# Moving two of four weight slots by 224 bytes and a region of SBUF by 512

**Profiler page.** The page is one execution under the profiler, slowest core; times in us unless marked ns, Lnnn a source line. Parts: engine busy times, 40 slices in busy tenths (PEclk is TensorE's granted clock), DMA queues, the critical chain, the costliest instruction groups (busy, mean ns, idle before and its releaser), DMA issues.

```text
span 2103.9 us, 41240 instructions
## 1 busy us (share of the span) xinstructions
PE 2074.6 (99%) x17698; PEld 2045.1 (97%) x17698; DVE 1570.1 (75%) x2256; ACT 1030.8 (49%) x1339; POOL 15.4 (1%) x23
## 2 busy tenths in 40 slices
PE   8999999999999999998999999999999999999998
PEld 8999999999999999998999999999999999999998
DVE  7988788688687888778756786777866676666656
ACT  6444444444445566654567566544444344344443
POOL 1000000000000000000000000000000000000000
PEclk9999999999999999999999999999999999999999
DMA  7898888889675788658654745579866656666663
GB/s 268 298 343 283 293 304 305 276 286 325 220 253 163 263 284 284 219 176 309 208 153 129 194 150 184 176 230 322 298 190 182 190 181 192 189 181 191 188 184 120
DMA packets 248749, 483.01 MB, mean 230 GB/s; under 512 B 26347, under 2 KB 59735, under 8 KB 248311
## 3 DMA queue, kind: packets, MB, share of 16 engines
q1 hardware_dynamic: 247807, 480.16, 70.2%
q0 software_dynamic: 528, 0.15, 0.0%
q10 hardware_dynamic: 232, 0.06, 0.0%
HBM read 478.17 MB, written 8.44 MB: 231 GB/s over the span
## 4 chain that ended last, share of the span: by engine, by line
PE 97%; DMA 1%; DVE 1%; ACT 1%; issue 0%; POOL 0%; SPq 0%; DVEq 0%; ACTq 0%; POOLq 0%
PE acc L1930 91%; PE side L1930 3%; PE sums L1930 2%; PE sums L2205 1%; DMA mod_raw<-in_w_mod 1%; DMA vec_rows<-in_b_q_norm_g 0%; DVE w_lo L1205 0%; PE sums L2013 0%; ACT w_hi L637 0%; POOL vec_rows L611 0%; DVE mod_raw L1193 0%; POOL vec_rows L607 0%; ACT silu_row L732 0%; PE side L2529 0%; ACT m_prob L922 0%
## 5 line engine op out<-in xcount | busy, mean ns | idle before, releaser
L1205 DVE TENSOR_TENSOR w_lo<-raw,w_hi 128x1024 fp32r<-128x1024 f32 x681 | 831.1, 1229 | 431.2 <-ACT w_hi L637 423.2
L637 ACT ACTIVATE w_hi<-raw 128x1024 fp32r<-128x1024 f32 x681 | 718.2, 1059 | 850.5 <-PE acc L1930 749.3
L1930 PE MATMUL acc<-h_hi,w_hi 128*128 128x256 f32 x3600 | 863.4, 282 | 12.1 <-DVE xT L1335 7.3
L1930 PE MATMUL acc<-h_lo,w_hi 128*128 128x256 f32 x3600 | 855.2, 280 | 0.0
L1930 PEld LDWEIGHTS acc<-h_hi,w_hi 128*128 128x128 f32 x3600 | 680.7, 190 | 22.9 <-issue 14.5
L1930 PEld LDWEIGHTS acc<-h_lo,w_hi 128*128 128x128 f32 x3600 | 679.8, 189 | 0.1
L1930 PE MATMUL acc<-h_hi,w_lo 128*128 128x256 f32 x3600 | 493.4, 280 | 0.2 <-DVE w_lo L1205 0.2
L1930 PEld LDWEIGHTS acc<-h_hi,w_lo 128*128 128x128 f32 x3600 | 452.0, 189 | 0.4 <-DVE w_lo L1205 0.4
L1193 DVE SCALAR_TENSOR_TENSOR mod_raw<-mod_raw,silu_row 128x1024 f32<-128x1024 f32 x192 | 234.2, 1220 | 11.7 <-DMA mod_raw<-in_w_mod 11.7
L1930 PE MATMUL acc<-f_hi,w_hi 128*128 128x256 f32 x704 | 169.8, 281 | 0.0
L1930 PE MATMUL acc<-f_lo,w_hi 128*128 128x256 f32 x704 | 169.7, 281 | 0.0
(11 more groups left out here) (338 smaller groups left out, 2107.4 us busy)
## 6 DMA issues: line engine op xcount, KB each, us to landing
mod_raw<-in_w_mod SPq DMA_DIRECT2D x192, 512.0 KB, 6.3
raw<-in_w_up SPq DMA_DIRECT2D x176, 512.0 KB, 3.9
raw<-in_a_w_in SPq DMA_DIRECT2D x128, 512.0 KB, 5.0
raw<-in_w_down SPq DMA_DIRECT2D x88, 512.0 KB, 4.3
raw<-in_a_w_out SPq DMA_DIRECT2D x64, 512.0 KB, 5.6
raw<-in_w_in SPq DMA_DIRECT2D x52, 512.0 KB, 3.8
raw<-in_b_w_in SPq DMA_DIRECT2D x40, 512.0 KB, 5.4
raw<-in_a_w_group SPq DMA_DIRECT2D x32, 512.0 KB, 5.5
```

The source lines that it names most:

```text
L637: last = act.activation(w_hi[s][:, :], raw[s][:, :], ACT.Copy)
L1205: last = dve.tensor_tensor(w_lo[s][:, :], raw[s][:, :], f32(w_hi[s][:, :]), ALU.subtract)
L1930: return pe.matmul(o, lhsT, rhs, start=start, stop=stop, skip_group_check=True)
```

**Timings so far.**

- time before, median of 2 runs: 2091.08 us (2077.44 to 2104.72)
- the profiled execution: 2105.69 us, span 2103.9 us
- TensorE products busy (17698): 2074.6 us, 99% of the span
- TensorE weight loads busy, beside the products: 2045.1 us, 97%
- VectorE busy: 1570.1 us, 75%
- ScalarE busy: 1030.8 us, 49%
- read from HBM: 478.17 MB, 231 GB/s over the span
- mean granted TensorE clock: 0.992

**Computes.**

```python
def pool_mixer_layer(x, norm_g, w_in, w_group, scale, w_out):
    h = rmsnorm(x, norm_g)
    proj = h @ w_in                       # 2048 x 8192
    ...
    y = jnp.einsum('bsgc,gcd->bsgd', pooled, w_group).reshape(B, S, W_A) * scale
    y = y * jax.nn.silu(gate)
    return x + y @ w_out                  # 4096 x 2048
...
def conv_ffn(h, w_up, conv_w, conv_b, w_down):
    u, g = jnp.split(h @ w_up, 2, axis=-1)     # 2048 x 11264
    ...
    return (jax.nn.silu(u) * g) @ w_down       # 5632 x 2048
```

**Patch.** The third and fourth slots of `w_hi` and of `w_lo` get 224 bytes more of offset, the block of `w_lo` slots begins 256 bytes later, and `MID` moves up by 512 bytes. In all, the slots `w_hi` c and d move by 224 bytes, `w_lo` a and b by 256, `w_lo` c and d by 480; `w_hi` a and b stay. The slots get letters in their names instead of numbers.

```diff
-LOW, MOD_AT, W_AT, MID, H_AT, FAR = 16512, 73824, 82048, 114880, 148288, 181056
+LOW, MOD_AT, W_AT, MID, H_AT, FAR = 16512, 73824, 82048, 115392, 148288, 181056
+W_PAD = (0, 0, 224, 224)
...
-        ring = home(W_AT, MID)
-        w_hi = [ring(f"w_hi{s}", [P, SLAB], F32R) for s in range(RING)]
-        w_lo = [ring(f"w_lo{s}", [P, SLAB], F32R) for s in range(RING)]
+        def w_slot_at(part, s):
+
+            at = W_AT + part * (16384 + 256) + s * 4096 + W_PAD[s]
+            return home(at, MID)
+
+        w_hi = [w_slot_at(0, s)(f"w_hi_{'abcd'[s]}", [P, SLAB], F32R) for s in range(RING)]
+        w_lo = [w_slot_at(1, s)(f"w_lo_{'abcd'[s]}", [P, SLAB], F32R) for s in range(RING)]
```

**Estimate beforehand.** The prediction took TensorE's products to bound the kernel nearly everywhere the weight slots are used. It summed 0 us from instructions, 0 from waits and a few us of drift to 2089 us, range 2066 to 2110 us.

**Effect.** The edit cost 1.4% of the run time.

The kernel takes 2112.73 us in the median (2110.86 to 2126.98, 11 runs), beside 2090.72 us before (2076.14 to 2128.83, 10 runs); the ratio is 1.0143, with a 95% interval of 1.0095 to 1.0192. It is slower, by about 1.4%. This ratio is one of means, and leaves out the two longest executions of before (2127.75 and 2128.83 us), which lie over 1.5% above its fastest; with them it is 1.0104. The profiled execution took 2111.18 us, with a span of 2109.4 us; that of before happened to be a long one, 2105.69 us, so the spans of the two traces differ by 5.5 us only.

The account below looks back on a forecast made before the run.

Parts of the forecast that it names:

- TensorE bounds the kernel: Nearly everywhere the weight slots are used: TensorE is 97% of the chain of waits, busy 2074.6 of 2103.9 us.
- nothing but its pitch could count: Products on TensorE: no instruction, byte or wait changes, 0 us from each, so only the products' pitch could matter.
- the splits: Splitting a slab: 1.06 us on ScalarE, 1.23 on VectorE, against 2.8 us of products; some ns either way end no wait.
- the one from the two rates to the cause: Products at 112.6 ns around 300 us, 117.1 around 1550, same slots and clock; so neither addresses nor traffic seemed the cause.
- a few us of drift: Pitch of the TensorE products: the only nonzero term in the sum, beside 0 us from instructions and 0 from waits.
- The counter-argument: SBUF collision spread to the first 630 us by new offsets: 4% longer there, about 25 us, 2116 us; no separate chance.
- The range of 2066 to 2110 us: Whole kernel: range around the forecast, justified by earlier runs lying between 2077 and 2105 us.
- The forecast of 2089 us: Whole kernel: predicted time after the change, with 0 us from instructions and waits and a few us of drift.
- that the change would stay within 2%: Whole kernel: chance 0.90, beside 0.07 for faster by over 2% and 0.03 for slower by over 2%.

**Why the prediction was wrong.**

The main cause: the change leaves the third and fourth weight slots 224 bytes off the place they had relative to the activations, and each product whose weights lie there takes up 118.3 ns of the stream, from its start to the next one's, and not 113.3. With those 224 bytes taken back alone, the kernel took 2100.01 us, beside 2104.08 us for the kernel before in the same group of runs (ratio 0.9995, interval 0.9938 to 1.0053), and all four slots ran at 113.3 to 113.4 ns; with all four slots moved, and not two, it took 2145.59 us, with 118.3 ns in all four.

- That TensorE bounds the kernel, and that nothing but its pitch could count, was right. TensorE idles for 29.3 us of the span before (2103.9 - 2074.6) and 29.2 us after (2109.4 - 2080.2), and the splits take the same 1.06 and 1.22 us.
- The step that failed is the one from the two rates to the cause: "Both stretches cycle through the same four slots, ... so neither the slots' addresses nor the traffic looks like the cause", and with it the term of "a few us of drift". The two stretches of the trace before, 444 and 427 products in 50 us, showed that the rate can change while the addresses stay. They could not show that the rate stays when the addresses change. The term was 32.6 us between two executions in which the unmoved slots run at the fast rate in the early and the late stretch (spans of 2076.8 us with the 224 bytes taken back, and of 2109.4 us after).
- The counter-argument named a collision in SBUF that would make the first 630 us run at the slow rate, 2116 us in all. The size was near to what came, but where it would be lost was not: half of the products are slow in the early and in the late stretch alike, and the other half stay at 113.3 to 113.5 ns in both, where the execution traced of before ran late at 117.8 ns in all four slots.
- What the place of a slot has to be compared with was shown by moving the activations h, in traces from 50 to 530 us. With neither moved, products with h had a pitch of 113.3 ns; with all slots 224 bytes up, 118.3; with h moved as well, by the same amount modulo 256, 113.3 to 113.6, while the unmoved activations stayed at 118.2 to 118.3 in the same execution; with h alone moved, by 32 bytes, 117.6. Either place of the slots and either place of h is fast with one place of the other and slow with the other one. So it is where the weight tile and the activations lie relative to each other, and not the place of either in SBUF alone, nor the writes of ScalarE and VectorE. How much a place costs does not follow from the distance modulo 256 by itself: 120.0 to 120.1 ns with two slots moved up by 32 bytes, 117.6 with h moved down by 32.
- The range of 2066 to 2110 us was drawn from two executions of before. Its later runs went from 2076 to 2129 us. The slow rate in the late stretch, 4.5 ns on 5470 products, makes an estimate of 24 us of this, and in the early stretch it would make 19 more; no execution of before above 2106 us was traced. With two slots moved the short executions are gone: the fastest of 11 after took 2110.86 us. The forecast of 2089 us supposed a level that the kernel before does not keep, and the median of 2112.73 us lies 2.7 us above the range; that the change would stay within 2%, with a chance of 0.90, came true, but not for the reason given: two slots of four lost 5 ns a product, and that happens to be less than 2%.

One pair of rows of the trace before pointed at addresses, and the prediction passed over it. The tile `y_mid` holds the same kind of activations as `y`, but by the kernel's offsets it starts 128 bytes off it modulo 256:

```profile
L1930 PE MATMUL acc<-y_hi,w_hi x384: 276/276/278, 170.5 to 628.0; 128*128 128x256 f32 x192
L1930 PE MATMUL acc<-y_mid_hi,w_hi x128: 279/279/280, 540.4 to 584.4; 128*128 128x256 f32 x128
```

From one start to the next, products with `y_mid` took 117.8 ns, in this trace and in that with the 224 bytes taken back, and those with `y`, before and behind them, 113.3 to 113.4. That is no proof, since 117.8 ns is also the rate that the kernel before takes at times with activations at unmoved places.

What picks the rate of 113.3 or 117.8 ns in the kernel before stays open, and so does what inside the chip ties the pitch to two addresses; no run here bears on either.

**What to carry to other kernels.**

When TensorE is busy all the time, count its products per stretch, and compare the stretches: a rate that changes at the same granted clock is time that no busy share shows. The addresses of the stationary and of the moving tile are then a parameter of the kernel, to be tried together: a shift of 32 to 224 bytes of one against the other cost 4 to 7 ns on each product of 113 ns here. And a time that scatters over 2.5% from one execution to the next needs several executions before a range is drawn from it.

**What the runs showed of the hardware that was not expected.**

Large products of float32r with 256 columns, each with a weight load of its own, ran at different pitches with the same instructions and a granted clock of 1.00, which is 2.4 GHz: 113.3 ns, 117.6 ns (an uneven sequence from 115 to 122), 117.8 ns (117 to 119), 118.3 ns (uneven, 115 to 123), and 120.0 ns. The rates of 113.3 and 117.8 ns occur at the same addresses.

The Trainium skill's page "SBUF — State Buffer", section "Who interferes with whom", gives TensorE two read ports, one for the moving operand and one for the weights, calls them independent, and says that "PE and ACT never wait on anyone". This case's runs do not bear out the independence for the speed of a stream of products: with the moving tile shifted by 32 bytes and everything else in place, the pitch went from 113.3 to 117.6 ns, and with the weights shifted too it was back at 113.3 to 113.7. The pitch depends on the two addresses together, and the measurement decides; whether it is the ports at which the two reads meet, no run here shows.

The Trainium skill's page "TensorE: Matmul & The Clock Gate", section "Back-to-back issue gap", gives N / 2.4 + 2.5 ns for an isolated product on a warm clock, which is an estimate of 109.2 ns for 256 columns, and says that in a stream with weight loads both operations set the spacing. The best pitch here, 113.3 ns, is near that; no term of that section has an address in it, and the runs show up to 6.7 ns that come from addresses.
